# Second layer of a two-layer decoder trunk: four modulation-weight tiles are issued before the input projection's weights

**Profile.** How to read it: one execution, slowest core, us unless ns; L and a number is a source line. 1 busy time by engine, 2 the same in 40 slices (tenths; PEclk the granted TensorE clock), 3 DMA queues, 4 the chain that set the end, 5 groups by cost and what they waited for, 6 DMA issues and landing times.

```text
span 1374.1 us, 28722 instructions
## 1 busy us (share of the span) xinstructions
PE 1274.6 (93%) x9625; PEld 790.0 (57%) x9625; DVE 466.1 (34%) x1098; ACT 247.3 (18%) x511; POOL 158.0 (11%) x587
## 2 busy tenths in 40 slices
PE   3889999899799999999688999999999999999994
PEld 0465576566466665666346557666666666656662
DVE  1533542223222222232652354232323223223235
ACT  0134121111111111111112412111111111111111
POOL 0000021111111111121000002012111111211110
PEclk8999999999899999999889999999999999999997
DMA  9993859999999999999998394859989999999991
GB/s 345 376 374 136 368 189 422 420 421 421 421 421 421 420 421 420 396 390 410 397 370 320 125 367 165 340 232 410 421 344 422 421 420 421 421 421 395 389 414 41
DMA packets 77326, 496.32 MB, mean 361 GB/s; under 512 B 12072, under 2 KB 12080, under 8 KB 21440
## 3 DMA queue, kind: packets, MB, share of 16 engines
q1 hardware_dynamic: 77248, 495.16, 88.7%
HBM read 494.04 MB, written 1.08 MB: 360 GB/s over the span
## 4 chain that ended last, share of the span: by engine, by line
PE 85%; DVE 5%; DMA 5%; issue 2%; SPq 2%; ACT 1%; POOL 0%; DVEq 0%; ACTq 0%; POOLq 0%
PE ps L854 30%; PE ps L876 15%; PE ps L786 9%; PE ps L897 8%; PE ps L796 4%; PE ps L719 4%; DMA ring<-in_w_ada 3%; PE ps L590 2%; PE ps L742 2%; DVE flex L1196 1%; PE ps L654 1%; DMA ring<-in_w_exp_gate 1%; PE ps L561 1%; PE ps L822 1%; PE ps L869 1%
## 5 line engine op out<-in xcount | busy, mean ns | idle before, releaser
L854 PE MATMUL ps<-ring,w 128*64 128x256 f32 (+1 forms) x3776 | 424.4, 383 | 2.4 <-ACT w L1023 1.8
L854 PEld LDWEIGHTS ps<-ring,w 128*64 128x64 f32 (+1 forms) x3776 | 268.7, 127 | 72.8 <-issue 15.8
L876 PE MATMUL ps<-ring,w 128*64 128x512 f32 (+1 forms) x944 | 215.0, 597 | 0.0
L854 PE MATMUL ps<-flex,w 128*32 128x256 f32 x736 | 167.1, 386 | 19.1 <-issue 17.9
L854 PE MATMUL ps<-w 128*32 128x256 f32 x736 | 167.6, 386 | 0.0
L1423 DVE SCALAR_TENSOR_TENSOR w<-ps,w 128x256 f32<-128x256 f32 x59 | 28.6, 484 | 388.9 <-PE ps L854 388.9
L786 PE MATMUL ps<-hx,scat 128*128 128x512 f32 x488 | 143.2, 417 | 0.9 <-issue 0.9
L1410 DVE CAST scat<-ps 128x512 fp32r<-128x512 f32 x118 | 81.6, 692 | 164.5 <-PE ps L876 164.5
L1017 ACT ACTIVATE w<-ps 128x512 f32<-128x512 f32 x122 | 72.9, 598 | 300.4 <-PE ps L786 300.4
L854 PEld LDWEIGHTS ps<-flex,w 128*32 128x32 f32 x736 | 80.1, 111 | 75.1 <-issue 32.6
L897 PE MATMUL ps<-scat 128*128 128x512 f32 x472 | 123.3, 403 | 0.0
(11 more groups left out here) (227 smaller groups left out, 1230.1 us busy)
## 6 DMA issues: line engine op xcount, KB each, us to landing
ring<-in_w_exp_gate SPq DMA_DIRECT2D x88, 1024.0 KB, 18.2
ring<-in_w_exp_up SPq DMA_DIRECT2D x88, 1024.0 KB, 20.7
ring<-in_w_exp_down SPq DMA_DIRECT2D x88, 1024.0 KB, 21.1
ring<-in_w_ada SPq DMA_DIRECT2D x48, 1024.0 KB, 10.3
flex<-in_w_exp_gate SPq DMA_DIRECT2D x20, 1024.0 KB, 11.7
w<-in_w_exp_gate SPq DMA_DIRECT2D x20, 1024.0 KB, 14.6
flex<-in_w_exp_up SPq DMA_DIRECT2D x20, 1024.0 KB, 13.3
w<-in_w_exp_up SPq DMA_DIRECT2D x20, 1024.0 KB, 16.3
```

The costliest lines, as they stand in the source:

```text
L854: last = mm(ps[unit * g:unit * g + unit, bank, 0:F], hTb[:, kt, unit * g:unit * g + unit], weights(k)[:, kt, :], start=kt == 0, stop=kt == ...
L876: last = mm(ps[unit * g:unit * g + unit, bank, :], midT[:, f, unit * g:unit * g + unit], down_w(k)[:, f, half * 512:(half + 1) * 512], sta ...
```

**Timings so far.**

| | us |
|---|---|
| median of 3 runs | 1374.81 |
| lowest, highest | 1372.57, 1377.99 |
| profiled execution, its own time | 1375.86 |
| profiled execution, span | 1374.1 |
| PE busy | 1274.6 (93%) |
| DVE busy | 466.1 (34%) |
| q1, the DMA queue with nearly all bytes | 88.7% of 16 engines' span |

**Computes.**

```
cond = silu(c)
for l in range(2):
    sh1, sc1, g1, sh2, sc2, g2 = split(cond @ w_ada[l] + b_ada[l], 6)
    h = x * (1.0 + sc1) + sh1
    u, q_lat, kv_lat, k_rope = split(h @ w_in[l])          # w_in: 1024 x 960
    mixed = concat(pool(u), attention(q_lat, kv_lat, k_rope)) @ w_out[l]
    x = layer_norm(alpha * x + g1 * mixed)
    h = x * (1.0 + sc2) + sh2
    x = layer_norm(alpha * x + g2 * (shared_expert(h) + routed_experts(h)))
```

**Patch.** In the second layer SyncE issues modulation tiles 4 to 7 and then the two parts of w_in, instead of the other way round. No transfer, wait or computation is added or dropped.

```diff
@@ -446,8 +446,8 @@
                     ada_tiles(l, 2, 4)
                     sp.wait_ge(s["gath_done"], (used + l) * 2)
                     passed(sp)
+                    ada_tiles(l, 4, 8)
                     load_w_in(l)
-                    ada_tiles(l, 4, 8)
                 else:
                     ada_bias(l, 0)
                     ada_tiles(l, 0, 8)
```

**Predicted.** The prediction took transfers to bound the second layer's start, with 19.34 us of waits on modulation tiles before the projection. A gain of 7.7 minus 0.3, 7.4 us, gave 1367.4 us, range 1363.5 to 1371.5.

**Effect.** New time over old: 0.9952, so close to no change.

| us | before | after |
|---|---|---|
| median of 6 runs each | 1376.39 | 1369.53 |
| lowest, highest | 1372.57, 1378.50 | 1367.42, 1372.03 |
| profiled execution, span | 1374.1 | 1365.6 |
| profiled execution, mean granted clock of TensorE | 0.969 | 0.978 |

The ratio after to before is 0.9952, with a 95% interval of 0.9935 to 0.9969: about 6.6 us faster, between 4.3 and 8.9.

The account below looks back on a forecast made before the run.

Parts of the forecast that it names:

- Tile 4 near 674, tile 7 near 681.5, at 2.5 us per MB: Second layer's start: issued first, the tiles escape w_in's 9.4 us delay; TensorE is done with tile 7 near 683.5.
- The LayerNorm on VectorE is the next wait, and caps the gain at 7.7 us: Before the projection: LayerNorm ends at 685.82, so the bias addition can move from 693.56 only to about 685.85.
- The projection starts near 691: Second layer: transposes and modulation follow the bias addition unchanged, so the projection starts near 691 instead of 698.84.
- The rest of w_in lands near 691 and is needed near 696: Second layer's projection: w_in, issued near 673, lands in time; the rest is needed only after three of eight steps.
- VectorE's tiles 8 to 15 end a little before the projection: During the projection: these tiles follow w_in as they followed tile 7; up to a microsecond late would cost that much.
- A gain of 7.4 us, kept by the rest of the layer: Second layer: 7.7 minus 0.3 us, kept because the rest of the layer's loads are released by the same steps.
- The larger chance, 0.57: Whole kernel: chance 0.57 of faster by over 0.5%, against 0.38 within 0.5% and 0.05 slower.
- The slower way: Queue not in order: rest of w_in lands near 711, projection ends near 728 instead of 724.6, 1378 us; slower 0.05.

**Why the prediction was right in its sum, and where a step of it failed.**

The main cause is the order of the queue. With the input projection's weights, the 3.84 MB of w_in, issued first, the last of the eight tiles for the shift and scale was through TensorE only 7.75 us after VectorE was ready to add the bias; with the tiles first, the bias addition moved 7.54 us earlier, counted from the first step of the LayerNorm ahead of it. That it is the order, and the last tile alone that counts, was shown by moving only three of the four tiles: the kernel then took 1377.89 us against 1375.73 of before, ratio 1.0019 (1.0009 to 1.0029), and TensorE waited 11.72 us for the tile left behind. The Trainium skill, "DMA: Bandwidth & Descriptors", section "Two DMAs through the same engine are not ordered", says that within one queue of a DMA engine descriptors start in the order in which they were queued; the trace with three tiles moved agrees, with the tile behind w_in used 13.66 us after the tile ahead of it, where neighbours in the queue are 2.5 apart.

Point by point:

- *Tile 4 near 674, tile 7 near 681.5, at 2.5 us per MB.* Right: they were used at 673.95 and 681.46.
- *The LayerNorm on VectorE is the next wait, and caps the gain at 7.7 us.* Right: the bias addition followed it after 0.22 us. With two of the LayerNorm's steps left out, the addition came another 1.9 us earlier.
- *The projection starts near 691.* Right: 690.71, 7.5 us earlier counted from the LayerNorm.
- *The rest of w_in lands near 691 and is needed near 696.* Off on both sides, without harm. It landed near 693.8: the queue first ran nearly empty for 2 us (25 GB/s from 668 to 670) and bias rows of 0.5 MB passed beside it: with them issued later it landed 1.4 us earlier. And three of eight steps of a projection of 25.8 us take 9.7, so it was needed near 700.
- *VectorE's tiles 8 to 15 end a little before the projection, or are late by up to a microsecond; 0.3 us were set aside for it.* This is the step that failed. They were late by 1.75 us: TensorE ended the projection and then waited 1.88 us for VectorE's last tile. The prediction let them follow w_in as they had followed tile 7. But before the change what held tile 8 was its issue and not the queue: SyncE issues it only after the LayerNorm, eight bias rows and three small vectors. It was issued 21.03 us after the LayerNorm's first step, into a queue that had nearly run dry (81 GB/s from 690 to 692), and was taken at 26.27. With the change it was issued at 21.40, while w_in was still on its way, and was taken at 28.92. VectorE ended the last of the eight 48.92 after that step instead of 47.48. The copy of the projection's result had waited 7.2 us for the projection; 7.5 of gain on one side and 1.44 of delay on the other turned that into a delay of 1.75 by VectorE. In a second trace of the same kernel tile 8 was taken at 28.73. With a shorter LayerNorm the projection began 1.95 us sooner and the copy behind it still came no earlier, so it is these tiles that set the copy.
- *A gain of 7.4 us, kept by the rest of the layer.* The gain at the copy is 5.75 us (5.94 in that second trace), and the times agree with that: 6.6 us by the ratio 0.9952 (0.9935 to 0.9969), 5.9 by 0.9957 (0.9941 to 0.9972) when the change was run again. The larger chance, 0.57, stood on a gain of over 0.5%; these measure 0.48 and 0.43%, with intervals that reach to either side of it. The profiled executions differ by 8.5 us, but 0.46 of that arose ahead of the LayerNorm, and 2.46 in the next stretch, where TensorE's granted clock stayed at 1.2 GHz for a shorter time. That does not come from the change: with the same change and three small loads moved, the stretch took 10.76 us, as long as before (10.74), against 8.28.
- *The slower way, in which w_in and tiles 8 to 15 share the bandwidth.* Did not occur; the rest of w_in landed some 6 us before it was needed.

Why tile 8 is late by that much is settled only in part. Keeping the first 1.44 MB of w_in ahead of the tiles, so that the queue does not run empty, brought the copy 0.8 to 1.0 us forward and made the projection the last wait again (1367.49 us, ratio 0.9947, 0.9928 to 0.9966). Issuing the bias rows behind VectorE's last tile brought tile 8 forward by 0.8 to 1.0 us and the copy not at all. Issuing the three vector loads of 896 4-byte packets ahead of w_in brought 0.2 to 0.4 us. On the last, the Trainium skill, "DMA: Bandwidth & Descriptors", section "Specifications", asks for transfers of 512 B or more to reach the full rate; here the 896 packets below that, moved alone, account for no more than these 0.2 to 0.4 us. With the rows and vectors moved each by itself, tile 8 was still taken 4.4 to 5.1 us after w_in's landing, where a tile takes 2.5 in a full queue.

The packets in the traces show part of the reason. A full queue has 16 packets under way. Before the change the 8 KB packets of tile 8 took all 16 places within 0.7 us, and the tile landed 3.2 us later. With the change they held 12 places by 692.9, but only about 15 until 695.1, 3.2 us before the landing; the rest still went to packets of w_in (to 692.7), of the bias rows (to 694.7) and of the vectors. A tile has landed only when its last packet has, so one share in 16 that lags, which may be one of the 16 DMA engines, makes the whole tile late. Why one lags is not shown.

**What to carry to other kernels.**

In a queue that is served in the order of issue, put first what is waited for first, and count the bytes ahead of the last piece that is needed, not of the first: three tiles of four brought nothing. Then read the next two waits, not only the next one: the loads pushed back by the move have readers of their own, and the slack of those readers is the slack of before minus the whole gain and minus their own delay. A transfer that can be issued at once, ahead of others that wait for a buffer, also keeps the queue from running empty. And ask when a load is issued, not only what is queued ahead of it: before the change, w_in had long landed when tile 8 was issued behind the LayerNorm and eleven small loads.

**What the runs showed of the hardware that was not expected.**

How long TensorE's granted clock stayed at 0.50 (1.2 GHz), behind the same idle time of 2.91 us (2.44 in one trace), differed from trace to trace: the stretch of transposes and first query products took 8.28 to 8.95 us in six traces and 10.74 and 10.76 in two, whatever the order of the loads. A difference of 2.5 us between two single traces is thus no proof of anything; here it was most of the disagreement between the profiled spans (8.5 us) and what the copy had gained (5.75).

Landing did not keep the order of issue where two transfers meet. With the change, eight bias rows of 64 KB were issued 13 to 16 us behind w_in's second part, and seven of them landed before it (691.4 to 693.7, against 693.8). With the rows issued later w_in landed 1.4 us earlier, about what their 0.5 MB take at 2.5 us per MB. From 690 to 694 the queue moved 218 to 271 GB/s where 400 to 420 are usual. The rows are not all of that: with them out of the way, and only the vector loads left between w_in and tile 8, it still fell to 242 GB/s from 692 to 694 in that kernel's trace.
